# Two hybrid transformer layers on one core: the scan chunk in another order, and the mixed rows transposed in items of 128 columns inside the recurrence's last steps

## The chip, the core and the metric

The kernel runs on one core of a Trainium2 chip. TensorE (PE) multiplies matrices, VectorE (DVE) and ScalarE (ACT) compute elementwise and read its results from PSUM, GpSimd (POOL) computes elementwise on SBUF, SyncE (SP) issues most DMAs. Each engine works through its own list of instructions in order and waits on semaphores for the others. The metric is the device time of one execution in microseconds, median of several runs.

## The reference

Two layers follow each other on `x` of 1024 tokens by 1024 columns, in float32. What matters here is the first one:

```python
h = rmsnorm(x, pre_mix_norm[l])
proj = h @ w_in[l]
att = swa_sink_alibi(a_q, a_k, a_v, attn_sinks[l])
ssd = ssd_mixer(s_z, s_xbc, s_dt, ...)
gdn = gdn_mixer(g_qkv, g_z, g_b, g_a, ...)
mix = jnp.concatenate([att, ssd, gdn], axis=-1) @ w_out[l]
x = x + rmsnorm(mix, post_mix_norm[l])
```

`att` is attention of 4 heads over a window of 128 tokens with a sink (256 columns). `ssd` is a scan over chunks with a decaying state for 8 heads (512 columns): within a chunk `scores @ xc`, between chunks `y_off` from the state, then `(y + xs * d_skip) * silu(z)` and a norm of each group of 256 columns. `gdn` is a gated delta rule for 4 heads (256 columns): per chunk a unit lower triangular system is solved, and then a recurrence over the chunks makes `v_new`, the output and the state. After it come a feed-forward block and the second layer, which the change does not touch.

## The kernel before

The whole program is one list `s` of items, made by `schedule` (line 193). Every engine walks the same list and emits its own part of each item (the blocks at lines 1099, 1195, 1329, 1759 and 2243), so an item's place in the list is its place in every engine's queue. The kernel works on tiles of 128 tokens, `NT` = 8 of them, and a chunk c below is one such tile.

Results in PSUM that are not products of large matrices go to four `side` banks in turn: product number p of the list takes bank p mod 4 (`prod`, `bank`), and TensorE waits until the product four earlier has been consumed. Products `gemm` use four other banks.

Products are made in float32 from splits: each operand is a high part (`h_hi`, `w_hi`) and a low part (`h_lo`, `w_lo`), and three matmuls are added. So each transposed block is evicted twice: ScalarE writes the high part, VectorE the difference.

The stage of the change starts near 359 us. After the input products, the items of the scan follow, lines 228 to 236. For chunk c they are:

- `yd` c: TensorE multiplies `E` by `xc` (16 matmuls); VectorE adds the result to `mixs`.
- `ap` c: TensorE transposes the exponentials `asb` of the attention, ScalarE copies them to `apT`; VectorE makes `aden`, the reciprocal of the sum.
- `st` c: TensorE multiplies `Bt` by `xc`; VectorE adds the result to the state `Sst`; GpSimd computes `xs` * `dskip`, + `mixs`, * `zs` (lines 1306 to 1310, signal `gated`); ScalarE then squares the result with a sum (line 2069, signal `sq_ssd`).
- `sg` c+1: TensorE multiplies the `BC` blocks, VectorE multiplies both halves of `E` by it (lines 2716, 2717).
- `as` c+1: TensorE makes the attention scores with the bias, VectorE their maximum and three small operations (lines 2676 to 2679), ScalarE four exponentials.
- `ao` c: TensorE multiplies `apT` by `av`, VectorE scales the result into `atts`.
- `yo` c+1: TensorE multiplies `BC` by `Sst`, once `st` c has been consumed; VectorE makes `mixs` and decays `Sst`.
- `sa` c+2: TensorE makes the differences of the running sums, ScalarE eight exponentials `E` and `ed` (lines 2058, 2063); GpSimd computes `xc` = `xs` * `dts` (line 1301), waits for `ed`, and computes the second half `xc` * `ed` (line 1303).
- `inv` n: steps of the inversion of the 32 by 32 blocks, two VectorE operations each on up to 256 columns (lines 2726, 2728), both operands in SBUF. 31 steps stand behind chunks 0 to 5, five behind each and six behind the last. After the last step the inverse is stored, and reloaded in another layout by SP for the items `gx`.

GpSimd also issues, at `st` c and `r1` c, one DMA each that adds into `down_sums` in DRAM for a later stage.

The recurrence follows, lines 243 to 246: for each chunk `gx` (expand the inverse, on ScalarE), `ly` and `lx` (levels of the inversion), `uw`, and then `r1` c (VectorE makes `vn`, signal `rec_vn`) and `r2` c (output, state `Sbd`), each of which needs the one before. `sn` and `gn` compute the factors of the norms of the scan's and of the recurrence's rows (12 small VectorE operations each), and ScalarE (`sn`) and GpSimd (`gn`) apply them.

Then the three parts, `atts`, `xs` and `qkv`, are transposed: item `mx` j transposes half j (4 tiles) in 8 groups k of 128 columns, 4 transposes to a group and bank (lines 1497 to 1507); k 0 and 1 are attention, 2 to 5 the scan, 6 and 7 the recurrence. The items `tk` `wo` (h, j, hf) multiply half hf of the rows by the block of rows j of `w_out`, 24 matmuls of 512 columns each, and need only groups 2j and 2j + 1 of that half.

Of the kernel before, what the change touches and what calls it, by code (L numbers as in the profile page):

```python
# [19 lines left out]
ALU = mybir.AluOpType  # L20
ACT = mybir.ActivationFunctionType
# [171 lines left out]
def schedule(units):  # L193
# [34 lines left out]
    s += [("sa", 0), ("as", 0), ("sg", 0), ("sa", 1), ("yo", 0)]  # L228
    for c in range(NT):
        more = c + 1 < NT  # L230
        if more:
            s += [("yd", c), ("ap", c), ("st", c), ("sg", c + 1), ("as", c + 1), ("ao", c), ("yo", c + 1)]
            s += [("sa", c + 2)] * (c + 2 < NT) + [("inv", n) for n in islice(steps, (5, 5, 5, 5, 5, 6, 0)[c])]
        else:
            s += [("gi", 0), ("gx", 0), ("yd", c), ("ap", c), ("ly", (0, 5)), ("gx", 1), ("st", c), ("lx", (0, 5)), ("ao", c)]
            s += [("ly", (0, 6)), ("ly", (1, 5)), ("lx", (0, 6)), ("lx", (1, 5)), ("uw", 0), ("gx", 2)]
# [3 lines left out]
    def at(kind, c, lv=None):  # L240
        return [(kind, c if lv is None else (c, lv))] if 0 <= c < NT else []

    for c in range(NT):
        s += at("gx", c + 3) + at("ly", c + 1, 6) + at("r1", c) + at("ly", c + 2, 5) + at("lx", c + 1, 6) + at("r2", c)
        s += at("lx", c + 2, 5) + at("uw", c + 1)
        s += [("gn", n) for n in range(len(NORMED) - 1) if NORMED[n] == c] + [("sn", c)] * (c < 2)
    def tk(name, *parts):
        return [("tk", (name,) + x) for x in parts]

    s += [("mx", 0)] + tk("wo", (0, 0, 0), (0, 1, 0)) + [("gn", len(NORMED) - 1), ("mx", 1), ("load", 0)]  # L250
# [75 lines left out]
def products_of(item):  # L326

    kind, a = item
    made = {"sa": ["bc0", "bc1"], "rk": ["kT", "qT"], "rj": ["kq0", "kq1"]}
    if kind in made:  # L330
        return made[kind]
    if kind == "tk":
        return list(range(4)) if a[2] == 0 and a[3] == 1 else []
    if kind == "lx":
        return ["x", "t"] if a[1] == 5 else ["t"]
    if kind == "dm":
        return list(range(4)) if a[0] in SIDE and a[1] == 0 else []
    return list(range({"cols": 1, "norm": 8, "mx": 8, "smT": 1, "acs": 1, "convT": 2, "zT": 2, "avT": 2, "q2T": 2, "q2B": 4, "v2T": 2, "viT": 2, "ln": 2, "a2x": 1, "a2v": 0 if kind != "a2v" or a[1] else 1, "a2o": 1,
                       "a2t": 1, "sp": 1, "c3": 1, "ly": 1, "uw": 1, "pa": 1, "sg": 1, "yo": 1, "yd": 1, "st": 1, "r1": 1, "r2": 1,
                       "ap": 2, "ao": 1}.get(kind, 0)))  # L340


def build_program(nc, a, out):
# [177 lines left out]
    with ctx:  # L521
# [453 lines left out]
        def side_product(eng, key):  # L975

            p = prod[key]
            eng.wait_ge(side_done[p % 4], p // 4 + 1)
            return S[p % 4]
# [216 lines left out]
        def _(pool):  # L1196
# [7 lines left out]
            def split(n):  # L1204
# [11 lines left out]
                if slot == 4:  # L1216
                    side_product(pool, (("mx", (1)), KD - 1))
# [26 lines left out]
            for it in sched:  # L1244
# [50 lines left out]
                elif kind == "sa":  # L1295
# [34 lines left out]
        def _(pe):  # L1330
# [69 lines left out]
            def tokens(name, h, j, hf):  # L1400
# [6 lines left out]
                if h == 0:  # L1407
                    if name == "wo":
                        for k in (2 * j, 2 * j + 1):
                            side_consumed(pe, (("mx", hf), k))  # L1410
                    else:
                        pe.wait_ge(N["yT_lo"], 2 * j + 2)
# [46 lines left out]
            for it in sched:  # L1459
# [37 lines left out]
                elif kind == "mx":  # L1497
                    pe.wait_ge(N["mix_ssd"], 4 * j + 4)
                    pe.wait_ge(N["mix_gdn"], 4 * j + 4)
                    side_consumed(pe, (("ao", 4 * j + 3), 0))  # L1500
                    for k in range(KD):
                        b = bank((it, k))
                        for i in range(4):
                            c = 4 * j + i
                            src = atts[:, c, hslice(k)] if k < 2 else xs[:, c, hslice(k - 2)] if k < 6 else qkv[:, c, hslice(k - 6)]
                            last = tr(b[:, hslice(i)], src, ident)
                        done(last, (it, k))
# [23 lines left out]
                elif kind == "as":  # L1531
# [228 lines left out]
        def _(act):  # L1760
# [161 lines left out]
            for it in sched:  # L1922
# [74 lines left out]
                elif kind == "mx":  # L1997
                    for k in range(KD):
                        b = side_product(act, (it, k))
                        dst = hT[0][:, k, j * 512:j * 512 + 512]  # L2000
                        gain = mix_gain(k)
                        step(af(dst, b[:], ACT.Copy) if gain is None else af(dst, b[:], ACT.Identity, scale=gain), "hi_ready")
# [61 lines left out]
                elif kind == "st":  # L2064
# [41 lines left out]
                elif kind == "load":  # L2106
                    if j == 0:
                        for k in range(4, 8):
                            side_consumed(act, (("mx", 1), k))
# [134 lines left out]
        def _(dve):  # L2244
# [250 lines left out]
            for it in sched:  # L2495
# [88 lines left out]
                elif kind == "mx":  # L2584
                    t = slice(j * 512, j * 512 + 512)
                    for k in range(KD):
                        b = side_product(dve, (it, k))
                        low(hT[1][:, k, t], b[:], hT[0][:, k, t], (it, k), mix_gain(k))
# [85 lines left out]
                elif kind == "as":  # L2674
# [3 lines left out]
                    step(v.tensor_scalar(anm[:], amx[:], -1.0, None, ALU.mult))  # L2678
# [226 lines left out]
```

## Time and profile before

| | us |
|---|---|
| median of 3 runs | 2184.69 |
| lowest, highest | 2183.87, 2184.88 |
| the profiled execution, its own time | 2183.6 |
| its span, from first to last instruction | 2181.5 |

| engine | busy, us | share |
|---|---|---|
| PE | 2082.7 | 95% |
| PE weight loads | 1755.5 | 80% |
| DVE | 1289.4 | 59% |
| POOL | 992.9 | 46% |
| ACT | 955.8 | 44% |

The mean granted clock of TensorE is 0.982 of full. Matmuls are pipelined and their ends modelled, so a busy TensorE need not be at its peak: the starts of consecutive instructions tell more. In a timeline, the number in brackets at the end of a row is how long the engine sat idle before the instruction, and what released it.

### The profile page before, as it was taken

How to read it: one execution, taken by the hardware profiler on the slowest of the kernel's cores; microseconds unless marked ns; L12 is line 12 of the kernel's file. 1: busy time of each engine (PE TensorE's matmuls, PEld its weight loads, DVE VectorE, ACT ScalarE, POOL GpSimd, SP SyncE). 2: the span in 40 equal slices, each digit the busy share in tenths (PEclk: the TensorE clock that was granted, in tenths of full speed). 3: DMA queues.
4: the chain of work that ended last, by engine and by line, in shares of the span. 5: the costliest groups of instructions: out<-in, count | busy, mean ns of one | idle time of the engine just before them, and what ended most of it. 6: DMA issues, size and time to landing. Idle time of an engine off the chain costs nothing. (4 is left out here: it accounts for less than half of the span.)

```text
span 2181.5 us, 30041 instructions
## 1 busy us (share of the span) xinstructions
PE 2082.7 (95%) x10677; PEld 1755.5 (80%) x10685; DVE 1289.4 (59%) x1872; ACT 955.8 (44%) x1693; POOL 992.9 (46%) x723
## 2 busy tenths in 40 slices
PE   8999999889998999999999998989999999999997
PEld 7888877778786788888888877779998888887886
DVE  4443604867447743434469797789998864225522
ACT  4332215566224434343445655258884444443011
POOL 2333434444246688888850212210003469884344
PEclk9999998999999999999999999999999999999999
DMA  5233412363612122222245424210001112323331
GB/s 165 76 98 112 141 58 47 64 133 54 160 58 87 30 59 68 78 68 78 68 155 145 151 82 145 98 30 1 2 1 44 30 39 57 105 91 107 106 126 77
DMA packets 185892, 179.49 MB, mean 82 GB/s; under 512 B 27556, under 2 KB 147088, under 8 KB 184336
## 3 DMA queue, kind: packets, MB, share of 16 engines
q1 hardware_dynamic: 157568, 107.51, 17.1%
q10 hardware_dynamic: 19216, 46.99, 5.8%
q0 software_dynamic: 8960, 23.07, 4.8%
q8 instruction: 86, 1.41, 0.3%
q14 instruction: 62, 0.51, 0.1%
HBM read 150.81 MB, written 49.81 MB: 92 GB/s over the span
## 5 line engine op out<-in xcount | busy, mean ns | idle before, releaser
L1222 POOL TENSOR_SCALAR w_hi<-w_raw 128x1024 fp32r<-128x1024 f32 x67 | 76.5, 1141 | 467.9 <-issue 313.6
L1364 PE MATMUL gemm<-h_hi,w_hi 128*128 128x512 f32 x688 | 272.8, 396 | 4.5 <-POOL h_lo L1276 4.5
L1366 PE MATMUL gemm<-h_hi,w_lo 128*128 128x512 f32 x688 | 269.1, 391 | 0.0
L1365 PE MATMUL gemm<-h_lo,w_hi 128*128 128x512 f32 x688 | 269.0, 391 | 0.0
L968 POOL TENSOR_TENSOR w_lo<-wsum,w_hi 128x512 fp32r<-128x512 f32 x160 | 214.6, 1341 | 100.4 <-ACT w_hi L1841 92.4
L1841 ACT ACTIVATE w_hi<-wsum 128x512 fp32r<-128x512 f32 x171 | 108.5, 634 | 183.5 <-POOL wsum L959 95.0
L968 POOL TENSOR_TENSOR w_lo<-w_raw,w_hi 128x512 fp32r<-128x512 f32 x86 | 117.7, 1368 | 137.7 <-ACT w_hi L1841 133.1
L1225 POOL TENSOR_TENSOR w_lo<-w_raw,w_hi 128x1024 fp32r<-128x1024 f32 x67 | 166.1, 2480 | 5.6
L1446 PE MATMUL gemm<-h_hi,w_hi 128*128 128x512 f32 x416 | 161.9, 389 | 0.0
L1447 PE MATMUL gemm<-h_lo,w_hi 128*128 128x512 f32 x416 | 161.8, 389 | 0.0
L1448 PE MATMUL gemm<-h_hi,w_lo 128*128 128x512 f32 x416 | 161.8, 389 | 0.0
L1364 PEld LDWEIGHTS gemm<-h_hi,w_hi 128*128 128x128 f32 x688 | 129.9, 189 | 33.9 <-issue 8.2
L1366 PEld LDWEIGHTS gemm<-h_hi,w_lo 128*128 128x128 f32 x688 | 129.9, 189 | 27.5
L1365 PEld LDWEIGHTS gemm<-h_lo,w_hi 128*128 128x128 f32 x688 | 130.0, 189 | 25.5
L959 POOL TENSOR_TENSOR wsum<-w_raw,w_raw 128x512 f32<-128x512 f32 x96 | 129.4, 1348 | 7.5
L1271 POOL TENSOR_TENSOR wt<-h_lo 128x512 f32<-128x512 f32 x12 | 18.9, 1576 | 212.8 <-DVE aoT L2851 208.0
L2304 DVE SCALAR_TENSOR_TENSOR cacc<-cin,cols,cacc 128x1024 f32<-128x1024 f32 x42 | 65.6, 1561 | 84.1 <-ACT cacc L1800 83.1
L2370 DVE TENSOR_TENSOR ca<-m,gemm 128x512 f32<-128x512 f32 x32 | 22.0, 688 | 146.8 <-ACT m L1909 146.7
L1841 ACT ACTIVATE w_hi<-w_raw 128x512 fp32r<-128x512 f32 x130 | 82.4, 634 | 48.2 <-PE gemm L1448 36.0
L1446 PE MATMUL gemm<-cmb,w_hi 128*128 128x512 f32 x240 | 94.0, 392 | 2.9 <-POOL w_lo L968 2.9
L1448 PE MATMUL gemm<-cmb,w_lo 128*128 128x512 f32 x240 | 94.1, 392 | 0.0
L1447 PE MATMUL gemm<-cmb,w_hi 128*128 128x512 f32 x240 | 94.0, 392 | 0.0
(494 smaller groups left out, 5371.2 us busy)
## 6 DMA issues: line engine op xcount, KB each, us to landing
w_raw<-in_w_in SPq DMA_DIRECT2D x60, 512.0 KB, 4.0
down_sums<-in_ffn_w_down POOLq DMA_DIRECT2D x24, 768.0 KB, 7.2
w_raw<-in_ffn_w_gate SPq DMA_DIRECT2D x22, 512.0 KB, 4.1
w_raw<-in_ffn_w_up SPq DMA_DIRECT2D x22, 512.0 KB, 4.1
w_raw<-down_sums SPq DMA_DIRECT2D x44, 256.0 KB, 2.7
w_raw<-in_ffn_w_down SPq DMA_DIRECT2D x44, 256.0 KB, 2.9
w_raw<-in_w_out SPq DMA_DIRECT2D x16, 512.0 KB, 3.7
sig_spill<-quad ACTq DMA_DIRECT2D x5, 1024.0 KB, 3.9
```

The lines of the kernel that those rows point to most:

```text
L959: step(ops.tensor_tensor(wsum[sum_of[n]["buf"]][:], x, y, op), "w_sum" if who == "pool" else "w_sum_v")
L968: ops.tensor_tensor(quarter(wlo, slot), x, quarter(whi, slot), ALU.subtract).then_inc(w_split, 1)
L1222: gp.tensor_scalar(hi[:], raw[key % 4][:], 1.0, 0.0, ALU.mult, ALU.add).then_inc(pool_hi, 1)
L1225: gp.tensor_tensor(lo[:], raw[key % 4][:], hi[:], ALU.subtract).then_inc(w_split, 1)
L1364: mm(o, hi[:, k, m], act[0][:, k, t], start=k == 0, stop=False)
L1365: mm(o, hi[:, k, m], act[1][:, k, t], start=False, stop=False)
L1366: last = mm(o, lo[:, k, m], act[0][:, k, t], start=False, stop=k == kt - 1)
L1446: mm(o, hi[:, k, :], b[0], start=k == 0, stop=False)
L1447: mm(o, hi[:, k, :], b[1], start=False, stop=False)
L1448: last = mm(o, lo[:, k, :], b[0], start=False, stop=k == 3)
L1841: step(af(quarter(whi, slot), x, ACT.Copy), "w_quarter_hi")
L2304: step(v.scalar_tensor_tensor(out=buf[:], in0=cin[:, i:i + T], scalar=cols[:, wcol:wcol + 1], in1=buf[:], op0=ALU.mult, op1=ALU.add), "con ...
```

## The change

In the scan, `sa` c+2 is moved from the end of the chunk to behind `ap` c, and the inversion steps from the end of the chunk to behind it. GpSimd's part of `sa` becomes an item of its own, `sx`, and stands behind `st`; `as` is divided into `ax` (TensorE's part) and `as` (the rest), next to each other; ScalarE's part of `st` becomes `sq`, last of the chunk. The order of a chunk is then `yd` c, `ap` c, `sa` c+2, `inv`, `sg` c+1, `ax` c+1, `as` c+1, `st` c, `sx` c+2, `ao` c, `yo` c+1, `sq` c.

The two items `mx` of eight groups become sixteen items (half, k) of one group. Of half 0, k = 0, 1 and 5 stand behind `r1` 6, 4 and 2 behind `uw` 7, 6 and 3 behind `r1` 7, 7 behind `r2` 7. Of half 1, two stand ahead of the first `tk`, four between the first two, two behind the second. TensorE's wait now depends on k: for k below 2 the attention, below 6 the scan's norm, else the recurrence's norm. The work itself is the same. The negation of the maximum in `as` becomes a scalar_tensor_tensor, -2 x + x.

```diff
-    s += [("sa", 0), ("as", 0), ("sg", 0), ("sa", 1), ("yo", 0)]
+    s += [("sa", 0), ("sx", 0), ("ax", 0), ("as", 0), ("sg", 0), ("sa", 1), ("sx", 1), ("yo", 0)]
     for c in range(NT):
         more = c + 1 < NT
         if more:
-            s += [("yd", c), ("ap", c), ("st", c), ("sg", c + 1), ("as", c + 1), ("ao", c), ("yo", c + 1)]
-            s += [("sa", c + 2)] * (c + 2 < NT) + [("inv", n) for n in islice(steps, (5, 5, 5, 5, 5, 6, 0)[c])]
+            s += [("yd", c), ("ap", c)] + [("sa", c + 2)] * (c + 2 < NT) + [("inv", n) for n in islice(steps, (5, 5, 5, 5, 5, 6, 0)[c])]
+            s += [("sg", c + 1), ("ax", c + 1), ("as", c + 1), ("st", c)] + [("sx", c + 2)] * (c + 2 < NT)
+            s += [("ao", c), ("yo", c + 1), ("sq", c)]
         else:
-            s += [("gi", 0), ("gx", 0), ("yd", c), ("ap", c), ("ly", (0, 5)), ("gx", 1), ("st", c), ("lx", (0, 5)), ("ao", c)]
+            s += [("gi", 0), ("gx", 0), ("yd", c), ("ap", c), ("ly", (0, 5)), ("gx", 1), ("st", c), ("sq", c), ("lx", (0, 5)), ("ao", c)]
...
     for c in range(NT):
-        s += at("gx", c + 3) + at("ly", c + 1, 6) + at("r1", c) + at("ly", c + 2, 5) + at("lx", c + 1, 6) + at("r2", c)
+        s += at("gx", c + 3) + at("ly", c + 1, 6) + at("r1", c)
+        s += [("mx", (0, k)) for k in ((0, 1, 5) if c == 6 else (6, 3) if c == 7 else ())]
+        s += at("ly", c + 2, 5) + at("lx", c + 1, 6) + at("r2", c)
         s += at("lx", c + 2, 5) + at("uw", c + 1)
+        s += [("mx", (0, k)) for k in ((4, 2) if c == 6 else (7,) if c == 7 else ())]
...
-    s += [("mx", 0)] + tk("wo", (0, 0, 0), (0, 1, 0)) + [("gn", len(NORMED) - 1), ("mx", 1), ("load", 0)]
+    s += [("mx", (1, 0)), ("mx", (1, 1)), ("gn", len(NORMED) - 1)] + tk("wo", (0, 0, 0)) + [("mx", (1, k)) for k in range(2, 6)]
+    s += tk("wo", (0, 1, 0)) + [("mx", (1, 6)), ("mx", (1, 7)), ("load", 0)]
...
-                elif kind == "sa":
+                elif kind == "sx":
                     c, z = j, j % 2
...
                 elif kind == "mx":
-                    pe.wait_ge(N["mix_ssd"], 4 * j + 4)
-                    pe.wait_ge(N["mix_gdn"], 4 * j + 4)
-                    side_consumed(pe, (("ao", 4 * j + 3), 0))
-                    for k in range(KD):
-                        b = bank((it, k))
-                        for i in range(4):
-                            c = 4 * j + i
-                            src = atts[:, c, hslice(k)] if k < 2 else xs[:, c, hslice(k - 2)] if k < 6 else qkv[:, c, hslice(k - 6)]
-                            last = tr(b[:, hslice(i)], src, ident)
-                        done(last, (it, k))
+                    hf, k = j
+                    if k < 2:
+                        side_consumed(pe, (("ao", 4 * hf + 3), 0))
+                    elif k < 6:
+                        pe.wait_ge(N["mix_ssd"], 4 * hf + 4)
+                    else:
+                        pe.wait_ge(N["mix_gdn"], 4 * hf + 4)
+                    b = bank((it, 0))
+                    for i in range(4):
+                        c = 4 * hf + i
+                        src = atts[:, c, hslice(k)] if k < 2 else xs[:, c, hslice(k - 2)] if k < 6 else qkv[:, c, hslice(k - 6)]
+                        last = tr(b[:, hslice(i)], src, ident)
+                    done(last, (it, 0))
...
-                elif kind == "as":
+                elif kind == "ax":
+                    it = ("as", j)
...
-                elif kind == "st":
+                elif kind == "sq":
                     c, z = j, j % 2
                     act.wait_ge(N["gated"], c + 1)
...
-                    step(v.tensor_scalar(anm[:], amx[:], -1.0, None, ALU.mult))
+                    step(v.scalar_tensor_tensor(out=anm[:], in0=amx[:], scalar=-2.0, in1=amx[:], op0=ALU.mult, op1=ALU.add))
```

## Rows read from the trace of the kernel before

**Rows 1.** Page, busy time of each engine, share of the span and instructions:

```profile
PE 2082.7 (95%) x10677; PEld 1755.5 (80%) x10685; DVE 1289.4 (59%) x1872; ACT 955.8 (44%) x1693; POOL 992.9 (46%) x723
```

**Rows 2.** Busy times by stretch: length, engines (instructions), granted clock, DMA share, GB/s:

```profile
368.20:384.20 16.00, 14.09 (x79) 12.40 (x81) 8.37 (x17) 8.99 (x30) 7.04 (x6) 0.79 0.38 67
384.20:396.30 12.10, 11.45 (x82) 10.20 (x82) 10.76 (x26) 6.15 (x18) 7.08 (x6) 1.00 0.45 74
...
452.20:466.70 14.50, 12.24 (x64) 10.37 (x64) 10.58 (x26) 7.72 (x24) 5.94 (x5) 0.76 0.66 154
...
550.70:562.40 11.70, 9.83 (x53) 8.60 (x53) 7.30 (x20) 5.44 (x15) 3.48 (x4) 0.71 0.51 74
```

**Rows 3.** Waits, 355 to 600 us: engine, line, released by: total, times, longest:

```profile
POOL xc L1303 <- ACT ed L2063: 48.0, 8, 7.0
ACT mixs L2069 <- POOL xs L1310: 40.6, 8, 5.7
```

**Rows 4.** Timeline, GpSimd and ScalarE: start, duration, engine, line, operation, idle before:

```profile
401.65 1.04 POOL L1303 TENSOR_TENSOR xc<-xc,ed 128x512 f32<-128x512 f32 x1 [6.23 <-ACT ed L2063]
...
408.26 0.42 ACT L2069 ACTIVATE mixs<-xs 128x256 f32<-128x256 f32 x1 [5.50 <-POOL xs L1310]
...
415.79 1.22 POOL L1303 TENSOR_TENSOR xc<-xc,ed 128x512 f32<-128x512 f32 x1 [6.50 <-ACT ed L2063]
```

**Rows 5.** Timeline, the pieces of a chunk on VectorE and TensorE, and AB's load:

```profile
364.25 0.34 SPq L1170 DMA_DIRECT2D AB<-a_blocks  x1
...
368.25 1.97 PE L1650 MATMUL side<-xc,E 128*128 128x64 f32 x16 [0.66 <-DVE E L2717]
...
370.32 0.69 DVE L2782 TENSOR_TENSOR mixs<-mixs,side 128x512 f32<-128x512 f32 x1 [0.72 <-PE side L1650]
...
406.83 1.22 DVE L2676 TENSOR_REDUCE amx<-gemm 128x4 f32<-128x1024 f32 x1 [1.87 <-PE gemm L1544]
...
408.29 1.08 PE L1644 MATMUL side<-Sst,BC 128*128 128x256 f32 x4
...
425.61 0.42 DVE L2726 TENSOR_TENSOR w_raw<-AB,w_raw 128x256 f32<-128x256 f32 x1
...
429.71 0.41 DVE L2728 TENSOR_TENSOR w_raw<-w_raw,w_raw 128x240 f32<-128x240 f32 x1
```

**Rows 6.** Timeline, a small VectorE operation beside one of GpSimd:

```profile
421.06 1.27 POOL L1310 TENSOR_TENSOR xs<-xs,zs 128x512 f32<-128x512 f32 x1
421.11 1.24 DVE L2677 SCALAR_TENSOR_TENSOR amx<-amx,sinkb 128x4 f32<-128x4 f32 x1
```

**Rows 7.** Timeline, queues of VectorE and GpSimd with SBUF operands side by side:

```profile
719.58 1.28 POOL L968 TENSOR_TENSOR w_lo<-wsum,w_hi 128x512 fp32r<-128x512 f32 x1 [9.44 <-ACT w_hi L1841]
...
730.01 12.56 DVE L900 TENSOR_TENSOR h_lo<-hfull,h_hi 128x512 fp32r<-128x512 f32 x8
...
735.32 1.62 POOL L968 TENSOR_TENSOR w_lo<-wsum,w_hi 128x512 fp32r<-128x512 f32 x1
```

**Rows 8.** Timeline, the last steps of the recurrence, transposes and first products:

```profile
544.34 0.61 PE L1669 MATMUL side<-Sbd,uw 128*128 128x128 f32 x4
...
550.70 0.68 PE L1669 MATMUL side<-Sbd,uw 128*128 128x128 f32 x4 [1.42 <-ACT uw L2105]
...
553.12 1.94 PE L1675 MATMUL side<-vn,SQ 128*128 128x64 f32 x8 [1.29 <-DVE vn L2760]
...
560.34 4.68 DVE L2275 SCALAR_TENSOR_TENSOR h_lo<-side,cols,h_hi 128x512 fp32r<-128x512 f32 x6
...
562.35 0.47 PE L1421 MATMUL gemm<-w_hi,h_hi 128*128 128x512 f32 x1
...
569.49 0.73 POOL L1327 TENSOR_TENSOR qkv<-qkv,zg 128x256 f32<-128x256 f32 x1
...
573.36 1.03 PE L1506 MATMUL side<-con,atts 128*128 128x128 f32 x8
...
578.71 0.47 PE L1421 MATMUL side<-w_hi,h_hi 128*128 128x512 f32 x1 [0.22 <-DVE h_lo L2275]
```

More of the change, by code:

```diff
@@ L337, in products_of @@
         return list(range(4)) if a[0] in SIDE and a[1] == 0 else []
-    return list(range({"cols": 1, "norm": 8, "mx": 8, "smT": 1, "acs": 1, "convT": 2, "zT": 2, "avT": 2, "q2T": 2, "q2B": 4, "v2T": 2, "viT": 2, "ln": 2, "a2x": 1, "a2v": 0 if kind != "a2v" or a[1] else 1, "a2o": 1,
+    return list(range({"cols": 1, "norm": 8, "mx": 1, "smT": 1, "acs": 1, "convT": 2, "zT": 2, "avT": 2, "q2T": 2, "q2B": 4, "v2T": 2, "viT": 2, "ln": 2, "a2x": 1, "a2v": 0 if kind != "a2v" or a[1] else 1, "a2o": 1,
                        "a2t": 1, "sp": 1, "c3": 1, "ly": 1, "uw": 1, "pa": 1, "sg": 1, "yo": 1, "yd": 1, "st": 1, "r1": 1, "r2": 1,
@@ L1216, in split @@
                 if slot == 4:
-                    side_product(pool, (("mx", (1)), KD - 1))
+                    side_product(pool, (("mx", (1, KD - 1)), 0))
                 if n and low_by(n - 1) != "pool":
@@ L1409, in tokens @@
                         for k in (2 * j, 2 * j + 1):
-                            side_consumed(pe, (("mx", hf), k))
+                            side_consumed(pe, (("mx", (hf, k)), 0))
                     else:
@@ L1997, in _ @@
                 elif kind == "mx":
[L1998 to L2002, printed above, removed]
+                    hf, k = j
+                    b = side_product(act, (it, 0))
+                    dst = hT[0][:, k, hf * 512:hf * 512 + 512]
+                    gain = mix_gain(k)
+                    step(af(dst, b[:], ACT.Copy) if gain is None else af(dst, b[:], ACT.Identity, scale=gain), "hi_ready")
                 elif kind == "smT":
@@ L2108, in _ @@
                         for k in range(4, 8):
-                            side_consumed(act, (("mx", 1), k))
+                            side_consumed(act, (("mx", (1, k)), 0))
                         src = a["post_mix_norm"]
@@ L2584, in _ @@
                 elif kind == "mx":
[L2585 to L2588, printed above, removed]
+                    hf, k = j
+                    t = slice(hf * 512, hf * 512 + 512)
+                    b = side_product(dve, (it, 0))
+                    low(hT[1][:, k, t], b[:], hT[0][:, k, t], (it, 0), mix_gain(k))
                 elif kind == "smT":
```

## The prediction

> **What bounds the kernel now.** I read the page first: TensorE is busy 95% of the span [rows 1], so nearly everywhere only what TensorE does or waits for counts. Both edits lie between 359 and 579 us. Next I read the busy times chunk by chunk (a chunk runs from the first matmul of `yd` to that of the next). The seven periods from `yd` 0 at 368.2 to `yd` 7 at 466.7 last 98.5 us, 14.1 each, though TensorE has only 11.45 us of matmuls in the chunk from 384.2 to 396.3 that ran at the full clock (1.00, that is 2.4 GHz); other chunks show 0.79 and 0.76, so part of their time is at 1.2 GHz [rows 2]. Then the waits: GpSimd waits 48.0 us for ScalarE's `ed`, and ScalarE 40.6 us for GpSimd's gated `xs` [rows 3]. The timeline shows this as one loop: `xc`*`ed` at 401.65, a DMA issue and the three operations of `st`, ScalarE's squares at 408.26 (6.6 us), then squares, exponentials of `as` and of `sa`, and the next `xc`*`ed` at 415.79 (7.5 us); 14.1 us together [rows 4]. ScalarE takes items in schedule order, so the exponentials of `sa` c+2 stand behind squares that wait for GpSimd, and TensorE stops for the banks that they free. That is the loop the change cuts.
>
> **Part one, the scan chunk.** `sa` c+2 moves ahead to just after `ap` c and its GpSimd half becomes `sx`, the squares become `sq` and come last. GpSimd then no longer waits for `ed` (computed one step earlier), so the 14.1 us loop is gone. What is late next? TensorE's own floor is about 11.4 us. But the five inversion steps on VectorE also move: from behind `yo` c+1, where nothing waited for them, to between `ap` c and `sg` c+1. In order on VectorE now stand `yd`, `ap`, the inversion, `sg`, `as`, `st`; and TensorE's `yo` c+1 waits for the `Sst` sum of `st` c, with `yd` c+1 queued behind it. Without any disturbance: `yd`'s sum starts 2.07 after `yd` and takes 0.7 [rows 5]; `ap` 0.4 (two small operations and their gaps); ten inversion operations, 425.61 to 430.12, 4.5 us (3.9 where they are shorter) [rows 5]; `sg` two operations of 0.7 like `yd`'s, 1.4; the maximum 1.22 [rows 5] and three small operations, 1.9 in all; `st` 0.7; `yo` on TensorE 1.08 long, some 0.9 until the next can start [rows 5]. Sum 12.7 (12.1 in the shorter ones).
>
> Undisturbed is not what they will be. VectorE operations with two operands in SBUF do not run while a GpSimd operation runs: a sum of 4 columns begun at 421.11 ended at 422.35, as GpSimd's operation of 421.06 ended at 422.33 [rows 6]; eleven of the forty small operations of `as` and `ap` are held so. Where both have a queue, they alternate: eight such operations of 512 columns took 12.56 us, 1.57 each instead of 0.69, and GpSimd's went from 1.28 to 1.62 [rows 7]. The inversion has two SBUF operands in every step. Today it runs in the 6 us in which GpSimd waits for `ed`. After the change GpSimd's sum of `st` is released by the same `yd` eviction that precedes the inversion, and its product follows: two operations of 1.27, during which the inversion makes two steps instead of six, a loss of 1.9. At 8.8 us after `yd` the product of `st` c on TensorE (7.6 of matmuls before it, 1.1 itself) releases the two operations of `sx`, 1.04 each; an inversion of 4.5 us is then not over and loses 0.8 to 1.7. `xs`*`dskip` of the next chunk, started 1.2 us after `sx` as today, can hit the small operations behind the maximum: 1.1 more. So the period is 14.1 in the short chunks 1 and 4 and 16.4 in 2 and 3 (2.8 to `yd` evicted, 0.4, inversion to 10.5, `sg` to 12.0, `as` to 14.8, `st` to 15.5, `yo` 0.9). Chunk 5 has twelve short steps and the copy, 16.1; chunk 0, which also waits for low clock, 17.7; chunk 6 has neither inversion nor `sa`: 9.0. Together 103.8 us, 5.3 more than now.
>
> The clock comes on top. TensorE then stands 3 to 5 us in one piece in each chunk, ahead of `yo`. Today low granted clock follows stretches with stalls ([rows 2]: 0.79 and 0.76 beside 1.00), and `yo` and `yd` at 1.2 GHz lie on the path: up to 2.6 us a chunk, less what a later `st` product spares the inversion. Bounds 0 and +9 us over the stage; I take +4. Part one: **+9.5 us**, bounds +5 and +15.
>
> What the Trainium skill says of the same rows (page "SBUF — State Buffer", section "SBUF: two separate sides") is that this pair of ports is an exclusive lock held for the whole instruction, whoever starts first. The trace agrees that one blocks the other, but a pair of operations takes 1.57 and a gap, 1.6 to 1.7 [rows 7], where whole instructions in turn would take 1.28 + 0.69 = 1.97. By the page each blocked step would cost some 0.15 us more than by the rows, about 0.6 us a chunk and 3 us in the stage. The sum above goes by the rows.
>
> The smaller edits of part one: the negation in `as` as a scalar_tensor_tensor has the size and both operands in SBUF of the neighbours of [rows 6] (0.16 to 0.17 when free): nothing, or once 1 us. The earlier inversion needs `AB`, whose load is issued at 364.25 [rows 5]; its first step is due at 372.5, 8 us later, more than any load of this size here takes (2 to 6 us): nothing. The inverse is ready a chunk earlier, but the first use waits for ScalarE's order, as now: nothing. DMA issues of `down_sums` and the loads of `z` stay in their places among GpSimd's and SP's items; the periods of 9 to 17 us leave each of its DMAs time to land.
>
> **Part two, the transposes.** Today 544.34 (`r1` 6) to 578.71 (first products of the second half, `tk` (0,0,1)) is 34.4 us [rows 8]. In it TensorE waits 1.42 for `uw` and 1.29 for `vn`, and the two batches of 32 transposes take 6.5 (555.8 to 562.35) and 5.35 (573.36 to 578.71), bound by VectorE's evictions of 0.78 each [rows 8], where 32 transposes at full clock need 3.7 (0.9 for eight). After the change eight items lie in chunks 6 and 7 and eight between and behind the first products, whose 5.5 us of matmuls hide the evictions. The price is on VectorE and ScalarE, in whose queues the copies now stand inside the recurrence. Step by step from `r1` 6 at 544.3: `vn` 6 unchanged at 546.0; three evictions to 548.7; so `XT` of `lx` only at 549.4 (today 547.3) and `uw` 7 on TensorE 549.5 (today 547.7); ScalarE's squares and copy to 552.1; `r1` 7 at 552.15 (today 550.70); VectorE two more evictions to 554.4, then the twelve operations of `gn` 1 (2.45) to 556.9, then `vn` 7 to 557.3; `r2` 7 at 557.4 (today 553.12). Three more items and `tk` (0,0,0) at 560.1 (today 562.35); 5.5 for it, 1.8 for four items, 5.5, 0.9: `tk` (0,0,1) at 573.8. That is 4.9 earlier. The stall of 3.4 ahead of `r2` 7 makes low clock likely over `r2` 7 and what follows, as now (0.71 from 550.7 to 562.4 [rows 2]); products that stood behind it today would stand in it: a loss of 0 to 2.7. I take **-3.5 us**, bounds -5 and -1. Items (1,6) and (1,7) need `gn` 2 on GpSimd, which ends at 570.2 today [rows 8], behind a DMA issue, and is needed at 573: hidden by 3 us; if it slips, each us beyond that is one of stall. Everything behind 578.7 moves along unchanged: the same products, weights and loads in the same order.
>
> Sum: +9.5 - 3.5 = +6 us on the profiled execution's 2183.6 us (its span is 2181.5), which stands 1.1 below the median of the three runs, 2184.69. Forecast for the median: **2190.7 us**, slower by 0.27%.
>
> **The rivals.** (a) *VectorE isn't held*: GpSimd's operations fall beside `sg`, the maximum and other operations that read PSUM (always 0.69 in the trace even beside GpSimd), or VectorE wins the port. Periods are then 12.1 to 12.8, chunk 0 16.2, chunk 6 9.0: 87.7 us, -10.7; with part two -14.2: 2170.5 us, faster by 0.65%. It speaks for it that GpSimd's two `st` operations last only 2.6 of the 4.5; against it are all rows of [rows 6, 7]. (b) *Half of it*: the first two GpSimd operations hold the inversion, `sx` doesn't; periods about 14.1, so the order gains 0 to 5 us, with part two 2177 to 2185. (c) *The clock stays low*: the gap of 3 to 5 us in every chunk leaves `yo`, `yd` and `ap` at 1.2 GHz each time, +15 or more in the scan: 2196 to 2202. The point from which it decides is a gap in every chunk instead of every second. (d) *Part two backfires*: `gn` 1 and the evictions ahead of `vn` 7 cost more than the 8 us of eviction-bound transposes give back; from a `vn` 7 after 562 on it is a loss. With part one as forecast 2194. (e) *The order changes nothing*, since GpSimd is released late by something that I don't see: 2181 from part two alone.
>
> **How the numbers follow.** Forecast 0.48 (own range 2186 to 2197), (a) 0.17, (b) 0.15, (c) 0.10, (d) 0.04, (e) 0.06. A measurement of this kernel tells about 0.2% from no change, 4.4 us: 2180.3 to 2189.1. Slower: 0.34 of the forecast's 0.48, (c) and (d): 0.48. Same: 0.14 of the forecast, 0.09 of (b), 0.03 of (e): 0.26. Faster: (a), 0.06 of (b), 0.03 of (e): 0.26. The range from 2170 to 2200 takes in all but half of (a) and part of (c).
>
> **What would show it.** The first matmuls of `yd` 0 and `yd` 7: 108 us apart (forecast), 88 by (a), 98 by (e). GpSimd's wait for `ed` gone (below 5 of 48 us), TensorE's wait for VectorE's `Sst` sum new, some 15 to 25 us. Inversion operations with means of 0.6 and above instead of 0.36, and single ones over 1 us. `r1` 6 to `tk` (0,0,1) 31 us instead of 34.4, with `vn` 7 some 13 us after `r1` 6. I am wrong if the inversion's operations keep their 0.36.

## The result and the profile after

| | before | after |
|---|---|---|
| median, us | 2183.80 (6 runs) | 2198.28 |
| lowest, highest | 2180.89, 2184.88 | 2197.10, 2201.18 |
| the profiled execution | 2183.6 | 2201.18, span 2199.1 |
| mean granted clock | 0.982 | 0.975 |

The ratio after to before is 1.0067, 95% interval 1.0057 to 1.0078: slower by 0.67%, 14.5 us between the medians. One of the six executions of the changed kernel took 8100 us, and one of the four of `e10_dma_late` below 3690; both count in the medians, but not in the ratios and not in the lowest and highest (without them the medians are 2197.61 and 2238.17). The forecast was 2190.7: right in sign, 7.6 us short, and just outside the 2186 to 2197 that it gave as its own range.

The busy line of the page of after, to be compared with [rows 1]:

```profile
PE 2089.4 (95%) x10685; PEld 1768.2 (80%) x10685; DVE 1304.3 (59%) x1872; ACT 954.7 (43%) x1693; POOL 991.8 (45%) x723
```

VectorE is busy 14.9 us longer with as many instructions (x1872). Its instructions became longer. The starts on TensorE say where the time went:

| stretch, us | before | after | after, second profile |
|---|---|---|---|
| up to `yd` 0 | 368.3 | 369.1 | 368.2 |
| `yd` 0 to `yd` 7 | 98.4 | 114.5 | 112.7 |
| `yd` 7 to `r1` 0 | 18.6 | 19.8 | 19.8 |
| `r1` 0 to `r1` 6 | 59.1 | 62.0 | 62.0 |
| `r1` 6 to `tk` (0,0,1) | 34.4 | 32.7 | 32.8 |

The scan has lost 14 to 16 us, the last steps and transposes have gained 1.6 to 1.7. The seven periods are 20.8, 16.3, 16.7, 19.1, 16.3, 16.3 and 9.1. The windows of after for the second to the sixth chunk, columns as in [rows 2]:

```profile
389.86:406.16 16.30, 14.83 (x81) 13.86 (x80) 12.91 (x24) 6.77 (x21) 6.02 (x6) 0.76 0.13 29
406.16:422.90 16.74, 12.03 (x82) 11.01 (x80) 14.06 (x24) 8.65 (x28) 8.09 (x7) 0.86 0.58 95
422.90:441.97 19.07, 14.62 (x81) 13.50 (x80) 14.79 (x24) 7.83 (x24) 7.04 (x6) 0.77 0.22 40
441.97:458.22 16.25, 14.39 (x82) 13.52 (x80) 12.86 (x24) 7.02 (x21) 6.50 (x6) 0.79 0.16 37
458.22:474.49 16.27, 14.41 (x82) 13.43 (x81) 13.50 (x27) 7.83 (x25) 6.93 (x7) 0.79 0.58 136
```

The third busy time is VectorE's: 12.9 to 14.8, where [rows 2] has 10.8 in a good chunk. The clock, last but two, is low in each of these five. The waits of after between 355 and 600 us:

```profile
ACT asb L2040 <- DVE ads L2688: 38.6, 8, 7.0
POOL xs L1313 <- DVE mixs L2791: 30.1, 6, 7.8
...
PE side L1653 <- DVE Sst L2794: 19.4, 7, 4.9
...
POOL xc L1308 <- ACT ed L2072: 9.5, 2, 6.7
```

The loop of [rows 3] is gone: GpSimd waits 9.5 us for `ed` instead of 48.0, once before the first chunk and once inside it (6.7 us). TensorE's wait for `Sst`, not among the waits of before, is 19.4 us. ScalarE and GpSimd now both wait for VectorE. One chunk in the timeline (the fourth), columns as in [rows 4]:

```profile
422.90 3.51 PE L1659 MATMUL side<-xc,E 128*128 128x64 f32 x16
...
426.52 0.69 DVE L2791 TENSOR_TENSOR mixs<-mixs,side 128x512 f32<-128x512 f32 x1 [1.86 <-PE side L1659]
...
427.35 1.27 POOL L1313 TENSOR_TENSOR xs<-xs,mixs 128x512 f32<-128x512 f32 x1 [7.58 <-DVE mixs L2791]
...
427.65 1.25 DVE L2735 TENSOR_TENSOR w_raw<-AB,w_raw 128x256 f32<-128x256 f32 x1
...
428.69 1.33 POOL L1315 TENSOR_TENSOR xs<-xs,zs 128x512 f32<-128x512 f32 x1
428.93 1.37 DVE L2737 TENSOR_TENSOR w_raw<-w_raw,w_raw 128x256 f32<-128x256 f32 x1
...
433.51 0.41 DVE L2737 TENSOR_TENSOR w_raw<-w_raw,w_raw 128x240 f32<-128x240 f32 x1
...
436.68 1.28 POOL L1243 DMA_DIRECT2D down_sums<-in_ffn_w_down  x1 [0.42 <-POOL xc L1308]
436.85 2.22 DVE L2687 SCALAR_TENSOR_TENSOR anm<-amx 128x4 f32<-128x4 f32 x1
437.48 1.56 POOL L1311 TENSOR_TENSOR xs<-xs,dskip 128x512 f32<-128x512 f32 x1
...
439.30 0.69 DVE L2794 TENSOR_TENSOR Sst<-Sst,side 128x512 f32<-128x512 f32 x1
...
440.13 2.04 PE L1653 MATMUL side<-Sst,BC 128*128 128x256 f32 x4 [4.45 <-DVE Sst L2794]
```

The forecast order on VectorE is all there: `yd`, small operations, inversion, maximum, `st`, then `yo` after a gap of 4.45 us. The first two inversion operations take 1.25 and 1.37 beside GpSimd's two of `st`, the last 0.41. Not foreseen: the negation of 4 columns takes 2.22 us. It begins at 436.85, when GpSimd has only begun to issue its DMA, and ends with the `dskip` product, which takes 1.56 instead of 1.04. Three and two operations above 2 us stand in the two profiles of after, none above 1.24 in the scan of before.

### The profile page after: what moved, and what is told of

It reads as the page before. It is cut to its first block and busy times, and to the rows that moved or that the text cites. A ratio compares the mean times of both kernels' runs of the same rounds, so it can differ in the third digit from the quotient of the medians.

```text
span 2199.1 us, 30061 instructions
## 1 busy us (share of the span) xinstructions
PE 2089.4 (95%) x10685; PEld 1768.2 (80%) x10685; DVE 1304.3 (59%) x1872; ACT 954.7 (43%) x1693; POOL 991.8 (45%) x723
## 5 line engine op out<-in xcount | busy, mean ns | idle before, releaser
L1276 POOL TENSOR_TENSOR wt<-h_lo 128x512 f32<-128x512 f32 x12 | 18.9, 1575 | 212.7 <-DVE aoT L2860 207.9
```

## The experiments

All are compared with the kernel before on the same chip; a ratio is to it, with its 95% interval.

**The two halves apart.** In `e1_scan_only` the scan is as in after and the items `mx` stand in two batches of eight as before (the first three edits, against after); in `e2_items_only` it is the other way round (the last three).

```diff
-        s += [("mx", (0, k)) for k in ((0, 1, 5) if c == 6 else (6, 3) if c == 7 else ())]
...
+    s += [("mx", (0, k)) for k in range(8)] + tk("wo", (0, 0, 0), (0, 1, 0)) + [("gn", len(NORMED) - 1)]
+    s += [("mx", (1, k)) for k in range(8)] + [("load", 0)]
...
-            s += [("yd", c), ("ap", c)] + [("sa", c + 2)] * (c + 2 < NT) + [("inv", n) ...]
...
+            s += [("yd", c), ("ap", c), ("st", c), ("sq", c), ("sg", c + 1), ("ax", c + 1), ("as", c + 1), ("ao", c), ("yo", c + 1)]
+            s += [("sa", c + 2), ("sx", c + 2)] * (c + 2 < NT) + [("inv", n) ...]
```

> The scan in the new order, the sixteen mx items put back as two batches of eight where they stood before. Theory (the loss lies in the scan chunk): yd 0 to yd 7 about 114.5 us as in the changed kernel, r1 6 to tk (0,0,1) back to about 34.4, and the time 1.5 to 3.5 above the changed kernel's 2198.3, so 2200 to 2202. Rival (the items inside the recurrence cause part of the loss, for instance of the 4.1 us between yd 7 and r1 6): 2190 to 2196.

> The scan in the order of before (the items sx, sq and ax stand directly behind sa, st and ahead of as, so each engine has its old order), the mx items as in the changed kernel. Theory: yd 0 to yd 7 98 us, part two gives 1.7 to 3.5: 2180 to 2182. Rival (the 4.1 us lost between yd 7 and r1 6 belong to part two): 2184 to 2187.

Measured: e1 2200.41, ratio 1.0075 (1.0058 to 1.0092); e2 2179.77, ratio 0.9981 (0.9972 to 0.9991). So the whole loss is the scan's order, and the items alone gain 0.19%, some 4 us by the ratio and 3.1 by the medians (2182.89 for the kernel before beside it). `r1` 6 to `tk` (0,0,1) is 34.4 in e1 and 32.3 in e2. `yd` 0 to `yd` 7 is 116.9 in e1 and 97.0 in e2. Of e1's two theories the first holds. `r1` 0 to `r1` 6 took 59.1 in both, so the 2.9 us more in both profiles of after aren't fixed to that order: e1 has the same program up to `r1` 6.

**The inversion back at the chunk's end.** `e3_inversion_last`:

```diff
-            s += [("yd", c), ("ap", c)] + [("sa", c + 2)] * (c + 2 < NT) + [("inv", n) ...]
+            s += [("yd", c), ("ap", c)] + [("sa", c + 2)] * (c + 2 < NT)
...
-            s += [("ao", c), ("yo", c + 1), ("sq", c)]
+            s += [("ao", c), ("yo", c + 1), ("sq", c)] + [("inv", n) ...]
```

> The changed kernel, with the five inversion steps of a chunk back at its end, behind yo c+1 and sq c; everything else of the new order stays. Theory (the inversion on VectorE between ap and sg is what makes the chunk long; cutting the loop of GpSimd and ScalarE is a gain): periods of 11.5 to 12.7, yd 0 to yd 7 82 to 89 us, the inversion's means still above 0.36 where GpSimd runs beside it, and 2166 to 2174 in all, faster than before. Rival (the early place of sa, or the gap ahead of yo with its low clock, is the cause whatever the inversion does): yd 0 to yd 7 stays above 105, 2188 or more.

Measured: 2194.34, ratio 1.0050 (1.0030 to 1.0070), `yd` 0 to `yd` 7 112.4: the rival's ranges. My theory fell. The inversion's operations are back at 0.34 on average, as before, and yet nothing is won in the chunks (the 4 us by which the median is below after's lie behind `yd` 7). Waits of e3 from 384 to 467 us, and one row of its timeline:

```profile
POOL xs L1313 <- DVE mixs L2791: 30.1, 5, 6.3
...
PE side L1585 <- DVE mixs L2791: 9.1, 3, 3.2
```

```profile
440.62 0.46 PE L1585 MATMUL side<-negb,identb 128*128 128x512 bf16 x1 [3.15 <-DVE mixs L2791]
```

L1585 belongs to `sa`. With `sa` c+2 directly behind `ap` c, its second product needs the bank of `yd` c (the fourth before it), and `yd`'s eviction on VectorE stands behind the inversion: it ran at 439.87, though `yd` had started at 433.58. Everything behind it, GpSimd's sum too, starts late. Such a wait of 2.8 to 3.2 us stands in three of the seven chunks. In a fourth (400.51, at a clock of 0.80) there is none, but `yd`'s eviction stands behind the inversion there too, 5.7 us after `yd` started, where it is 2.0 to 3.6 in after. In the new order the inversion has no place that costs nothing: I had named one where it is on the path; there are two.

**GpSimd's hold.** `e4_short_gpsimd`: the three operations of `st` on 32 of the 512 columns. It leaves out the sum and the gate of the other 480, and `dskip`, in whose place `xs` is multiplied by itself, so its result is another.

```diff
-                    step(gp.tensor_tensor(h64(xs[:, c, :]), h64(xs[:, c, :]), widen(dskip[:], 64), ALU.mult))
+                    step(gp.tensor_tensor(xs[:, c, 0:32], xs[:, c, 0:32], xs[:, c, 0:32], ALU.mult))
...
-                    step(gp.tensor_tensor(xs[:, c, :], xs[:, c, :], mixs[z][:], ALU.add))
+                    step(gp.tensor_tensor(xs[:, c, 0:32], xs[:, c, 0:32], mixs[z][:, 0:32], ALU.add))
```

> The changed kernel; the three GpSimd operations of st work on 32 of the 512 columns (the skip, the sum and the gate of the scan's rows are left out for the rest), so that they hold VectorE for some 0.1 us each instead of 1.3 to 1.6. The DMA issues and sx stay. Theory (GpSimd's hold on VectorE and the queue each give a share): inversion means near 0.45, periods 13 to 15, yd 0 to yd 7 95 to 103 us, 2180 to 2188. Rival one (only the inversion's place in the queue counts): 112 us or more, 2196 or more. Rival two (the hold is nearly everything): periods of 12.1 to 12.7 as worked out undisturbed, 88 us, 2172.

Measured: 2184.87, ratio 1.0010 (1.0000 to 1.0020). The inversion operations of e4 beside those of after, from 355 to 490 us (busy, mean in ns, idle time before them):

```profile
L2737 DVE TENSOR_TENSOR w_raw<-w_raw,w_raw 128x31 f32<-128x31 f32 (+15 forms) x31 | 11.4, 369 | 1.1
```

```profile
L2737 DVE TENSOR_TENSOR w_raw<-w_raw,w_raw 128x31 f32<-128x31 f32 (+15 forms) x31 | 18.0, 581 | 1.1
L2735 DVE TENSOR_TENSOR w_raw<-AB,w_raw 128x31 f32<-128x31 f32 (+15 forms) x31 | 17.9, 578 | 1.1
```

`yd` 0 to `r1` 6 is 182.1 in e4, 196.3 and 194.5 in the two profiles of after, 176.1 before. So 12 to 14 of the 18 to 20 us that the scan's order costs up to `r1` 6 go with those three operations. The inversion alone is busy 13.8 us less than in after. (The edit also makes GpSimd's own list shorter, and the clock is 0.91 to 1.00 in three of the chunks, so not all of it need be the hold.) The one chunk of e4 at the full clock (432.09 to 445.07, five short inversion steps) lasted 12.98; the undisturbed sum of the prediction says 12.1 for it, and one small operation in it was held 0.7.

**The clock.** `e5_filled_gap` keeps TensorE at work in the gap ahead of `yo`:

```diff
                         if c > 0:
+                            for _ in range(20):
+                                tr(b[:, 0:P], ident, ident)
                             side_consumed(pe, (("st", c - 1), 0))
```

> The changed kernel with twenty transposes of the identity on TensorE ahead of the wait of yo c+1 for st c, into the bank that yo then overwrites (2.25 us at the full clock, 4.5 at half of it, in a stall of 4.7). Theory (the stall ahead of yo is followed by low clock, which adds 2 to 3 us to a chunk, since yd takes 3.5 instead of 1.9 and VectorE waits for it): granted clock 0.9 to 1.0 in the chunks instead of 0.76 to 0.86, periods of 14 to 15.5, yd 0 to yd 7 100 to 108, 2186 to 2192. Rival (the clock is low for another reason, or what VectorE holds is late anyway): 113 or more, 2197 to 2202.

Measured: 2194.92, ratio 1.0045 (1.0030 to 1.0060), between the two theories; `yd` 0 to `yd` 7 is 117.1, the rival's range and longer than in after. The windows of e5 for its third to sixth chunk:

```profile
403.73:419.74 16.01, 15.96 (x100) 15.22 (x100) 12.68 (x24) 7.46 (x24) 6.66 (x6) 0.81 0.20 41
419.74:435.72 15.98, 13.29 (x100) 12.46 (x100) 14.27 (x24) 7.84 (x26) 7.58 (x7) 1.00 0.45 70
435.72:452.47 16.75, 14.17 (x100) 13.10 (x100) 14.15 (x24) 8.66 (x29) 7.23 (x6) 0.95 0.44 78
452.47:470.61 18.14, 15.71 (x101) 14.83 (x101) 14.70 (x27) 7.01 (x22) 6.99 (x6) 0.86 0.42 104
```

The clock rose and the chunks hardly got shorter: the fourth took 15.98 at 1.00 beside 16.01 for the third at 0.81, both with five long inversion steps. Against that VectorE's busy time went from 12.7 to 14.3, and the first small operation behind the maximum has a mean of 1.34 us in e5, 0.77 in after. At the full clock `yd`'s eviction comes 1.6 us earlier, but the product of `st` is done early too, and GpSimd's `sx`, DMA issue and `dskip` then fall on VectorE: 0.8 us on the inversion and 0.8 on the small operations between these two chunks. From `yd` 0 to `yd` 6 e5 takes 103.0, after 105.4 and 103.5 (first and second profile).

The total of the stretch says less about the clock, for the edit adds work of its own. In the last chunk there is no stall to fill: the twenty transposes cost 2.2 us on the path there, the clock is 0.76 instead of 1.00, and the chunk lasts 14.2 instead of 9.1. `yd` 7 to `r1` 0 then gives back 3.2 (16.6). Together `yd` 0 to `r1` 6 is 194.5, as in the second profile of after.

**The DMA issue.** `e6_dma_ahead` moves the scan's eight issues into the stage before (the first new line), `e10_dma_late` into the recurrence (the second):

```diff
-          + [(kind, c) for c in range(NT) for kind in ("st", "r1")])
+          + [(kind, c) for c in range(NT) for kind in ("rj", "r1")])
+          + [(kind, c) for c in range(NT) for kind in ("uw", "r1")])
```

> The changed kernel with the scan's eight DMA issues of down_sums moved ahead of the scan (to the items rj). Theory (the DMA issue on GpSimd holds VectorE as an operation does: 2.2 us over the small operations and inversion steps beside it and the skip product): no VectorE operation of the scan above 1.7 us, the first small operation of as back from a mean of 0.77 to 0.4 or less, yd 0 to yd 7 shorter by 4 to 9 us, 2190 to 2195. Rival (the issue holds nothing, only GpSimd's skip product does): the same means, yd 0 to yd 7 112 or more, 2196 to 2200.

> The changed kernel with the scan's eight DMA issues of down_sums moved behind the scan, to the items uw of the recurrence, where GpSimd waits most of the time (moved ahead of the scan they lengthened the stage before it by about 20 us). Theory (an issue and the skip product behind it hold a small VectorE operation on the path for 2.0 to 2.4 us, in three to five chunks): no operation above 1.7, yd 0 to r1 6 of 190 to 193 us instead of 194.5 and 196.3, 2192 to 2197. Rival (the hold only moves to the next operation or is made up elsewhere): 194 to 197, 2198 to 2201.

Measured: e6 2213.29 (1.0131, 1.0108 to 1.0155), e10 2239.14 (1.0248, 1.0224 to 1.0272). The long operations went: the longest small operation near the scan of e6 is 1.66, beside the last of the moved issues. So the issue does hold VectorE. But no time came back in the scan: `yd` 0 to `yd` 7 is 112.1 in e6 and 114.8 in e10, 114.5 and 112.7 in after; `yd` 0 to `r1` 6 is 193.8 and 195.4, 196.3 and 194.5 in after. The first small operation fell to a mean of 0.51, but the third rose from 0.25 to 0.44. On the time the rivals were right, the hold is made up elsewhere, and both medians are ruled by something else, which neither theory had. GpSimd in e10, from its timeline:

```profile
550.65 1.28 POOL L1243 DMA_DIRECT2D down_sums<-in_ffn_w_down  x1 [4.25 <-issue]
558.24 1.23 POOL L1243 DMA_DIRECT2D down_sums<-in_ffn_w_down  x1 [6.31 <-issue]
559.03 1.09 POOL L1323 TENSOR_TENSOR kbv<-qkv,beta 128x256 f32<-128x256 f32 x1
```

Where a second such issue comes up soon after one, GpSimd stands 2 to 7 us ahead of it, so that they begin 6.1 to 9.1 us apart (12 of 15 in e10, 66.0 us of idle time between 320 and 620 us; 3 of 16 before, 15.4 us). The profile names no releaser (`issue`), but its landing times do: the issue of 550.65 lands 7.3 us later, at 557.9, and the next begins at 558.24. All 69 such gaps in the fourteen profiles end 0.26 to 0.33 us after the DMA before has landed, and no issue begins sooner after it, though the kernel has no such wait there. Issues that came up after the landing, the closest 8.1 us apart, had no gap. In e10 GpSimd then came late for `kbv` and the norm of `gn`, and TensorE waited up to 21.9 us for it; in e6 the stage before the scan became 22 us longer. One per chunk, spread over scan and recurrence so that nearly each has landed before the next comes up, is what makes these issues cheap.

**A smaller cut.** `e8_squares_last` has the items of part two and leaves the order of before, but for the squares, which go behind the exponentials of `sa`:

```diff
-            s += [("yd", c), ("ap", c), ("st", c), ("sq", c), ("sg", c + 1), ("ax", c + 1), ("as", c + 1), ("ao", c), ("yo", c + 1)]
-            s += [("sa", c + 2), ("sx", c + 2)] * (c + 2 < NT) + [("inv", n) ...]
+            s += [("yd", c), ("ap", c), ("st", c), ("sg", c + 1), ("ax", c + 1), ("as", c + 1), ("ao", c), ("yo", c + 1)]
+            s += [("sa", c + 2), ("sx", c + 2)] * (c + 2 < NT) + [("sq", c)] + [("inv", n) ...]
```

> The kernel with the items of part two, the scan in the order of before but for one move: the squares sq c stand behind sa c+2 (ScalarE's exponentials), the inversion last as before. It cuts the loop of GpSimd and ScalarE and touches no place of VectorE's and TensorE's. Theory (the loop sets the chunks of 13 to 15 us): GpSimd's wait for ed falls from 48 below 25, periods near 12.2, yd 0 to yd 7 86 to 92 us, 2168 to 2175. Rival (VectorE, busy 58.3 of 68 us in five chunks of before, and low clock set them, and the loop only fills what they leave): yd 0 to yd 7 95 to 99, 2178 to 2182.

Measured: 2176.94, ratio 0.9968 (0.9955 to 0.9982), faster than both kernels; against e2 (0.9981) the intervals overlap, so what the squares' move adds to the items of part two is not clear of noise. `yd` 0 to `yd` 7 is 91.6, at the upper end of the theory, 5.4 less than in e2 and 6.8 less than before. ScalarE's wait for the gated `xs` went from 40.6 to 0.9 us, but GpSimd's for `ed` only to 43.6, so the theory was wrong on that: GpSimd waits for `ed` whenever it has slack, and its wait was no measure of the loop. The clock is 1.00 in six of e8's seven chunks, before in three. But 4.5 of the us come back behind the scan: `yd` 7 to `r1` 0 is 23.1 instead of 18.6. `ly` starts 7.8 us after `yd` 7 instead of 5.7, as ScalarE's exponentials, squares and first `gx` (3.4 us each) stand in one queue, and what follows runs at low clock on TensorE. Up to `r1` 6 it is 175.5, against 176.6 in e2 and 176.1 before.

Three variants of it. `e11_squares_dma_late` is e8 with the issues at `uw` as in e10. `e12_squares_inv_ahead` takes the inversion steps earlier, `e13_squares_norm_late` moves `gn` 1 behind `r2` 7:

```diff
-            ... islice(steps, (5, 5, 5, 5, 5, 6, 0)[c])
+            ... islice(steps, (6, 6, 6, 6, 7, 0, 0)[c])
...
-        s += [("gn", n) for n in range(len(NORMED) - 1) if NORMED[n] == c] + [("sn", c)] * (c < 2)
+        s += [("gn", n) for n in range(len(NORMED) - 1) if NORMED[n] + (NORMED[n] == 6) == c] + [("sn", c)] * (c < 2)
```

> The kernel of e8 (squares last, the order of before otherwise, items of part two) with those DMA issues at the items uw. Theory (each chunk's issue stands between xc*ed and the st operations that release the squares, so 0.8 to 1.3 us of a chunk's GpSimd chain go): 2170 to 2175, against e8's 2176.9. Rival (GpSimd has slack in e8, since the squares are off the loop): 2176 to 2178.

> The kernel of e8 with the 31 inversion steps behind chunks 0 to 4 as 6, 6, 6, 6, 7 instead of 5, 5, 5, 5, 5, 6. Theory (in e8 the scan is 6 us shorter but yd 7 to r1 0 5 us longer, since ScalarE can expand the inverse only late; with the inverse a chunk earlier this comes back): yd 0 to r1 0 111 us or less instead of 114.8, 2172 to 2175. Rival (VectorE, 11.6 us busy in periods of 12.1 to 12.8, becomes the bound with 0.9 us more a chunk, and the wait before r1 0 is for ScalarE's exponentials, not for the inverse): 114 to 118, 2177 to 2180.

> The kernel of e8 with gn 1 (twelve small VectorE operations, 2.4 us, ahead of vn 7) moved behind r2 7. Theory (they lie on the path r1 7, vn 7, r2 7): r2 7 10.5 to 11.5 us behind r1 6 instead of 13.4, 2174.5 to 2175.5. Rival (TensorE fills the time with the transposes queued there, or GpSimd's gn 2 comes late instead): 2176.5 to 2178.

Measured: e11 2212.73 (1.0138, 1.0121 to 1.0154). Its scan is shorter (88.4, and `yd` 0 to `r1` 0 110.1 instead of 114.8), so here the issues do cost 3 to 5 us; the recurrence loses far more, as in e10. e12 2184.09 (1.0004, 0.9992 to 1.0015): the rival, more strongly than it said. `yd` 0 to `r1` 0 is 121.2, the periods alternate between 13.6 and 16: VectorE is busy 12.8 to 14.1 us in the second to sixth chunk, 10.7 to 12.7 in e8; that it is the bound is likely, but in the chunks near 16 it has 2 us to spare. e13 2179.99 (0.9980, 0.9969 to 0.9990), no gain over e8. Its timeline on TensorE:

```profile
552.63 0.68 PE L1677 MATMUL side<-Sbd,uw 128*128 128x128 f32 x4
...
555.53 1.08 PE L1683 MATMUL side<-vn,SQ 128*128 128x64 f32 x8 [0.62 <-DVE vn L2768]
...
574.37 1.97 PE L1513 MATMUL side<-con,qkv 128*128 128x128 f32 x8 [3.13 <-POOL qkv L1331]
```

`r2` 7 comes 10.9 us after `r1` 6 (544.62) as the theory says, 2.5 earlier, and then TensorE waits 3.13 us for GpSimd's norm (which stands behind a DMA issue that began only when the one before had landed) and works at half the clock behind it; `tk` (0,0,1) is as late as in e8 (31.4 and 31.2 us after `r1` 6). Both its theory and its rival happened.

**The changed kernel once more.** `e9_changed_again`, unedited, for a second profile:

> The changed kernel once more, unedited, for a second profile: its profiled execution took 2201.2, 2.9 above its median. Theory (the 4.1 us more between yd 7 and r1 6 are how the low clock fell in that one execution): 77.5 to 79.5 us there. Rival (they belong to the change): 81 to 82.5.

Measured: one execution, 2200.09; `yd` 7 to `r1` 6 is 81.8. The rival by that number, but e1 with the same program up to there took 78.8, after a last chunk of 13.2 instead of 9.1. The border `yd` 7 is a poor one; from `yd` 0 to `r1` 6 it is 196.3, 194.5 and 195.7 in the three profiles.

## Why the prediction was right in sign and 7.6 us short

- **The loop is cut, and VectorE takes its place.** Right in the main: `ed` 48.0 to 9.5 (below 5 said), `Sst` 19.4 (15 to 25 said), inversion means 0.58 (0.6 said) instead of the 0.34 of before, single ones over 1 us.
- **The hold on the inversion by the operations of `st`**, 1.9 us a chunk: right. The chunk at the full clock in e5 lasted 15.98, where 16.4 was forecast, and e4 gives 12 to 14 us for all of GpSimd's operations of `st`, where six times 1.9 are 11.4. Rivals (a) and (b) are out.
- **The terms that were mis-sized are the clock, +4, and the hold behind the maximum.** The mechanism of a chunk was right, and its path can be followed along VectorE from one eviction to the next in all six chunks with an inversion. Two terms of it are longer than forecast. The second chunk of after, 14.1 forecast and 16.3 measured, shows both:

```profile
389.86 3.51 PE L1659 MATMUL side<-xc,E 128*128 128x64 f32 x16
...
393.48 0.69 DVE L2791 TENSOR_TENSOR mixs<-mixs,side 128x512 f32<-128x512 f32 x1 [1.89 <-PE side L1659]
...
403.47 0.89 DVE L2688 TENSOR_TENSOR ads<-sinkb,amx 128x4 f32<-128x4 f32 x1
```

`yd` runs at half the clock, so its eviction starts 3.62 us after it instead of 2.00, and one small operation is held 0.7. The same reading of the six chunks gives for the clock 8.5 us in both profiles of after: 1.6 for `yd` in three chunks and 0.9 in a fourth, and 0.9 in each of three for `yo` (the next `yd` 1.84 behind it instead of 0.94). That is within the bounds of 0 and +9, but twice the +4. The hold behind the maximum is 7.0 and 5.0 us (the maximum and three small operations against 1.8 undisturbed), where the forecast had 1.1 in the third and fourth chunk and nothing in the second and fifth. The inversion, with what `st` and `sx` hold of it, took 5.3 to 6.9 us in the second to sixth chunk, at or below its forecast.
- **The DMA issue was called neutral** because it "stays in its place". It stays in GpSimd's list, but VectorE has another instruction beside it now: the first chunk was 20.8 and 18.9 instead of 17.7, the fourth 19.1 in both instead of 16.4, and each holds an operation of 2.2 us and more. Of the hold behind the maximum 4.2 and 2.1 us are such operations, but they are not shown to be lost time: without these issues (e6, e10) the stretch up to `r1` 6 was as long, 193.8 and 195.4.
- **Clock and hold are not independent.** The seven periods exceed their forecast of 103.8 by 10.7 and 8.9 us. In e5 the clock's share of the six chunks fell from 8.5 to 4.8 us and the hold behind the maximum rose to 8.7, as GpSimd's operations came earlier. So a higher clock alone gains little here; that the two never add is not so, as the fourth chunk of after has both. Rival (c) names the right time, 2196 to 2202, and its point of decision came true in six of the seven chunks. But its price of +15 for the clock was 8.5, and without the `st` operations' hold (e4) most of the loss is gone.
- **A slip in the sum:** the periods give +5.3 and the clock +4, which is +9.3; the forecast has +9.5.
- **Part two**, -3.5, bounds -5 and -1: measured -1.7 in the profile of after, -2.1 in e2's, and 3 to 4 us between the medians of e2. `r2` 7 came 13.4 us after `r1` 6 (13.1 forecast), and `tk` (0,0,0) to `tk` (0,0,1) is 13.8 (13.7 forecast). The difference lies in between, where `r2` 7 and the transposes ran at half the clock after the stall of 3.08 us:

```profile
557.18 1.94 PE L1683 MATMUL side<-vn,SQ 128*128 128x64 f32 x8 [3.08 <-DVE vn L2768]
...
560.73 1.91 PE L1513 MATMUL side<-con,atts 128*128 128x128 f32 x8
562.30 0.73 PE L1425 MATMUL gemm<-w_hi,h_hi 128*128 128x512 f32 x1
```

(the timeline of e2). The loss of 0 to 2.7 was near its upper end, not in the middle. How much of it falls was luck of the clock and not the order's doing: the same items, in kernels that differ only ahead of `r1` 6, took 31.2 (e4, e6), 31.3 (e5) and 29.6 (e3) from `r1` 6 to `tk` (0,0,1), with the same stall of 3.07 us in e3 and e4. In e3 the clock stayed full behind it, and `tk` (0,0,0) came 16.0 us after `r1` 6 (15.8 in the forecast without a loss) instead of 18.5. So part two is worth 1.6 to 4.8 us, and -3.5 lies in the middle. That the norm of `gn` 2 is hidden by only about 3 us fits e13: with `gn` 1 moved, TensorE waited for it.
- **"Everything behind moves along unchanged"** was meant for what follows 578.7 and held (-1.8 us there). Between `yd` 7 and `r1` 6 I forecast nothing, and 4.1 us were lost in both profiles of after, 1.2 in e1. Why the low clock falls there or not stays open, for part two too.
- The Trainium skill, page "SBUF — State Buffer", section "SBUF: two separate sides", says that the lock is held for the whole instruction. In the fourth chunk of after, shown further up, each of the first two inversion operations, 0.42 alone, ends 0.28 us after the GpSimd operation beside it (428.90 and 430.30 against 428.62 and 430.02), and GpSimd's two start 1.34 apart. Whole instructions in turn would be 1.27 + 0.42 = 1.69 a pair; the trace has less, and by it the hold costs 0.9 us for each inversion operation that is caught. The difference is some 0.35 us a pair, and the profile's spans of GpSimd are rough: the rows show that one engine blocks the other, and leave open how the overlap is shared.

## What to carry to other kernels

Before an item is moved ahead on one engine, look up what each other engine will do beside it: two-operand SBUF work of VectorE on the path wants a GpSimd that is idle just then, and GpSimd's DMA issues count as work. Follow a chunk along the queue of the engine that carries it, and price it once at either clock, with what the other engines do beside it at that clock: a clock that rises lets GpSimd start earlier, and its hold can eat what the clock gave. When a loop is to be cut, try the smallest move that cuts it: one item moved on one engine (e8) took away the 40.6 us that ScalarE waited for GpSimd and left the stretch up to `r1` 6 at 175.5 us (176.1 before), where the full new order brought it to 194.5 and 196.3.

## What was not expected of the hardware

- A DMA issue on GpSimd holds VectorE's small SBUF operation, and the GpSimd operation that follows is longer: 1.28 for the issue, 1.56 instead of 1.04 for `dskip`, 2.22 instead of 0.16 for the negation; without the issues (e6) nothing above 1.7. Moving the issues away made the scan no shorter in the new order (e6, e10), and 3 to 5 us shorter in e8's (e11).
- GpSimd idles ahead of such an issue until the one before has landed, and 0.26 to 0.33 us more (69 gaps in fourteen profiles, no exception), so closely queued ones begin 6.1 to 9.1 us apart (66.0 us of idle time over 15 issues in e10). Each moves 512 or 768 KB, which lands 5.8 and 7.2 us later at the median in e10.
- A granted clock of 1.00 instead of 0.81 left two neighbouring chunks of e5 equally long, 16.0 us: what TensorE gained VectorE lost to GpSimd.
